# Seven waits of TensorE moved and the rotation's last sum on GpSimd, in a hybrid attention and state-space decoder block on eight cores

## The diff under test

- *Banks*: a projection's banks are free after the rotation's products and ScalarE's copy, no longer after its sum; the sum is computed by GpSimd, and the products have two sets of buffers after the first six units. GpSimd walks the attention list and issues the weights' loads between the sums.
- *Maxima*: in the innermost group's steps the differences of maxima and their exponential come one piece later, behind the copy of the outputs; the merging weights come in s4.
- *Halo*: the three columns of a convolution's halo are computed and copied ahead of the projection they belong to (the tile's last use is then the projection).
- *dt bias*: VectorE adds it ahead of its wait for the last attention result.
- *Reloads*: the stored results of the state-space part are loaded back in seven pieces behind gates 17 to 23, no longer in three behind gate 16.
- *Weights' halves*: the output projection does the first half of the columns for four token blocks, then the second half, with four buffers of residual rows.
- *Head*: x is squared into a buffer of its own, x blocks and projections are interleaved otherwise, and two weights' loads start earlier.

```diff
+        self.xjunk = carve(12288, [128, D], BF16)
...
-        self.ra = carve(57344, [128, NO], F32)
-        self.rb = carve(61440, [128, NO], F32)
+        self.ra = [carve(o, [128, NO], F32) for o in (57344, 101376)]
+        self.rb = [carve(o, [128, NO], F32) for o in (61440, 105472)]
...
-        self.xres = [carve(79872 + i * 8192, [128, D], F32) for i in range(2)]
+        self.xres = [carve(o, [128, D], F32) for o in (79872, 88064, 0, 57344)]
...
-    out += x("qr", 4) + [za[0]] + x("t", 4) + x("qrt", 5) + x("q", 6) + x("e", 4) + x("rt", 6) + x("q", 7) + x("e", 5) + x("rt", 7) + x("e", 6) + x("e", 7)
-    out += [za[1]]
-    prev = []
-    for u, ns in ((za[2], (8,)), (za[3], (9,)), (q[0], (10,)), (q[1], (11,)), (k[1], (12, 13)), (k[3], (14, 15))):
+    out += x("qr", 4) + [za[0]] + x("t", 4) + x("qr", 5) + x("q", 6) + x("e", 4) + x("r", 6) + x("qr", 7) + [za[2]]
+    out += x("t", 5) + x("t", 6) + x("e", 5) + x("t", 7) + x("e", 6) + x("e", 7)
+    prev, there = [], []
+    for u, ns in ((za[1], (8,)), (za[3], (9, 10)), (q[0], (11, 12)), (q[1], (13,)), (k[1], (14, 15)), (klo[0], ()), (k[3], ())):
         for n in ns:
             out += x("q", n)
-            if prev:
-                out += x("e", prev.pop(0))
+            if there:
+                out += x("e", there.pop(0))
             out += x("r", n)
-        for p in prev:
-            out += x("e", p)
+        for n in there:
+            out += x("e", n)
         out.append(u)
-        for n in ns:
+        there = []
+        for n in prev:
             out += x("t", n)
+            if there:
+                out += x("e", there.pop(0))
+            there.append(n)
         prev = list(ns)
         if u[0] == "qk":
             out.append(("rope",) + u[1:])
-    for p in prev:
-        out += x("e", p)
+    assert not prev
+    for n in there:
+        out += x("e", n)
+    klo = klo[1:]
...
+def turn_buffer(n):
+
+    return 0 if n < 6 else n % 2
...
+O_PIECES = [(_t, _k) for _h in range(2) for _t in range(4) for _k in (2 * _h, 2 * _h + 1)] + [(_t, _k) for _t in range(4, 8) for _k in range(4)]
+
+
+def o_bank(tb, n):
+    return (0, 4, 2, 6)[tb] + n % 2 if tb < 4 else 4 * (tb % 2) + n
...
-            if p == 16:
-
-                SP.wait_ge(*ev.at("halo mm", 7))
-                SP.wait_ge(*ev.at("YGT", 6, 7))
-                for q2 in range(2):
-                    SP.dma_start(out=m.xnT[:, q2 * 8:(q2 + 1) * 8, 0:NO], in_=m.YGT[q2 * 1024:(q2 + 1) * 1024, :].rearrange("(k p) t -> p k t", p=128),
-                                 ).then_inc(*ev.sig("yt_landed", "YT", by=16))
-                SP.wait_ge(*ev.at("taps", 7, 5, 1))
-                SP.wait_ge(*ev.at("silu", 7, 5, 1))
-                SP.wait_ge(*ev.at("tm mm", 7, 4, 1))
-                SP.wait_ge(*ev.at("tm mm", 7, 3, 1))
-                SP.wait_ge(*ev.at("hist mm", 7, 3))
-                SP.dma_start(out=m.YTb, in_=m.YGT[2048:3584, :].rearrange("(k p) t -> p k t", p=128)).then_inc(*ev.sig("ytb_landed", "YTb", by=16))
+            if p in (17, 18, 19, 20):
+
+                q4 = p - 17
+                if q4 == 0:
+                    SP.wait_ge(*ev.at("halo mm", 7))
+                    SP.wait_ge(*ev.at("YGT", 6, 7))
+                SP.dma_start(out=m.xnT[:, q4 * 4:(q4 + 1) * 4, 0:NO], in_=m.YGT[q4 * 512:(q4 + 1) * 512, :].rearrange("(k p) t -> p k t", p=128),
+                             ).then_inc(*ev.sig("yt_landed", "YT", by=16))
+            elif p in (21, 22, 23):
+
+                q4 = p - 21
+                if q4 == 0:
+                    SP.wait_ge(*ev.at("taps", 7, 3, 1))
+                    SP.wait_ge(*ev.at("silu", 7, 3, 1))
+                    SP.wait_ge(*ev.at("tm mm", 7, 3, 1))
+                    SP.wait_ge(*ev.at("hist mm", 7, 3))
+                SP.dma_start(out=m.YTb[:, q4 * 4:(q4 + 1) * 4, :], in_=m.YGT[2048 + q4 * 512:2560 + q4 * 512, :].rearrange("(k p) t -> p k t", p=128),
+                             ).then_inc(*ev.sig("ytb_landed", "YTb", by=16))
...
+    def load(tb):
+        if tb >= 4:
+            SP.wait_ge(*ev.at("o scaled", tb - 4, 1))
+        elif tb == 3:
+            SP.wait_ge(*ev.at("merged", 15))
+        SP.dma_start(out=m.xres[tb % 4], in_=m.x[(T - NO) + tb * 128:(T - NO) + (tb + 1) * 128, :],
+                     ).then_inc(*ev.sig("x_landed%d" % (tb % 4), "xres", tb, by=16))
+    load(0)
+    load(1)
+    load(2)
+    SP.dma_start(out=m.fnw_b, in_=m.fnw_d[:, :]).then_inc(*ev.sig("fnw_landed", "fnw", by=16))
+    load(3)
+    for tb in range(7):
+        store(tb, 0)
+        store(tb, 1)
+        if tb < 4:
+            load(tb + 4)
...
-            free[b0] = free[b0 + 1] = ("roped",) + it[1:]
+            free[b0], free[b0 + 1] = ("turned",) + it[1:], ("qk copy",) + it[1:]
...
-            b0 = 2 * SLOT[it]
-            wait_bank(b0, b0 + 1)
-            proj(it, wb, 16, ct, lambda kc, tt: m.xnT[:, kc, h * 1024 + tt * 512:h * 1024 + (tt + 1) * 512], b0, (0, 1))
-            free[b0] = free[b0 + 1] = ("conv copied", g, i, h)
             if i == 5:
                 wait_bank(5)
                 for kc in range(KC):
                     ins = PE.matmul(out=bank(5)[:, 256:259], lhsT=wb[:, kc, 0:128], rhs=m.xnT[:, kc, 1021:1024], start=(kc == 0), stop=(kc == KC - 1))
                 ins.then_inc(*ev.sig("halo_done", "halo mm", g))
                 free[5] = ("halo copied", g)
+            b0 = 2 * SLOT[it]
+            wait_bank(b0, b0 + 1)
+            proj(it, wb, 16, ct, lambda kc, tt: m.xnT[:, kc, h * 1024 + tt * 512:h * 1024 + (tt + 1) * 512], b0, (0, 1))
+            free[b0] = free[b0 + 1] = ("conv copied", g, i, h)
...
+    def o_proj(tb, n, k0, k1):
+        b = o_bank(tb, n)
+        if k0 == 0:
+            wait_bank(b)
+        for kc in range(k0, k1):
+            ins = PE.matmul(out=bank(b), lhsT=m.mT[:, kc, tb * 128:(tb + 1) * 128], rhs=wo_cols(m, kc, n * 512, 512), start=(kc == 0), stop=(kc == KC - 1))
+        if k1 == KC:
+            ins.then_inc(*ev.sig("projected", "proj", "o", tb, n))
+            free[b] = ("res", tb, n)
 
     PE.wait_ge(*ev.at("merged", 13))
     for n in range(4):
         PE.wait_ge(*ev.at("wo", n))
-    for tb in range(2):
-        wait_bank(4 * tb, 4 * tb + 1)
-        o_proj(tb, (0, 1), 0, 14)
+    for tb, n in O_PIECES[0:4]:
+        o_proj(tb, n, 0, 14)
     PE.wait_ge(*ev.at("merged", 15))
-    for tb in range(2):
-        o_proj(tb, (0, 1), 14, 16)
-    for n in range(4, 8):
-        PE.wait_ge(*ev.at("wo", n))
-    for tb in range(2):
-        wait_bank(4 * tb + 2, 4 * tb + 3)
-        o_proj(tb, (2, 3), 0, 16)
-    for tb in range(2, 8):
-        for n in range(4):
-            wait_bank(4 * (tb % 2) + n)
-            o_proj(tb, (n,), 0, 16)
+    for tb, n in O_PIECES[0:4]:
+        o_proj(tb, n, 14, 16)
+    for tb, n in O_PIECES[4:]:
+        if (tb, n) == (0, 2):
+            for w in range(4, 8):
+                PE.wait_ge(*ev.at("wo", w))
+        o_proj(tb, n, 0, 16)
...
-            if n >= 3:
-                A.wait_ge(*ev.at("xT", n - 3))
-            A.activation(out=m.xsb[n % 3], in_=m.xin[n % 4], func=AF.Square, accum_out=m.stat[:, n:n + 1]).then_inc(*ev.sig("x_squared", "x squared", n))
+            if n:
+                A.wait_ge(*ev.at("x squared", n - 1))
+            A.activation(out=m.xjunk, in_=m.xin[n % 4], func=AF.Square, accum_out=m.stat[:, n:n + 1]).then_inc(*ev.sig("x_squared", "x squared", n))
...
-            if g == 0:
-                A.wait_ge(*ev.at("max gaps", hb, i))
-                A.activation(out=m.ex[i % 2], in_=m.ex[i % 2], func=AF.Exp, scale=SCALE).then_inc(*ev.sig("gaps_exp", "gap exp", hb, i))
         elif kind == "s3":
             _, hb, g, i = it
             nq, w = (128, 256) if g < 2 else (64, 512)
                 A.wait_ge(*(ev.at("Od", *old) if old[1] else ev.at("merged heads", old[0], old[2])))
             A.wait_ge(*ev.at("pv", hb, g, i))
             A.activation(out=m.Ob[i % 2][0:nq, 0:w], in_=bank(6)[0:nq, 0:w], func=AF.Copy).then_inc(*ev.sig("o_out", "o out", hb, g, i))
+            if g == 0:
+                A.wait_ge(*ev.at("max gaps", hb, i))
+                A.activation(out=m.ex[i % 2], in_=m.ex[i % 2], func=AF.Exp, scale=SCALE).then_inc(*ev.sig("gaps_exp", "gap exp", hb, i))
...
-            A.wait_ge(*ev.at("proj", *it))
+            if i != 5:
+                A.wait_ge(*ev.at("proj", *it))
             if i == 5:
                 A.wait_ge(*ev.at("halo mm", g))
                 A.activation(out=xr[:, 0:3], in_=bank(5)[:, 256:259], func=AF.Copy).then_inc(*ev.sig("halo_copied", "halo copied", g))
+                A.wait_ge(*ev.at("proj", *it))
...
+            if n >= 3:
+                V.wait_ge(*ev.at("xT", n - 3))
...
-                V.wait_ge(*ev.at("roped", *QKS[n - 1][1:]))
+                V.wait_ge(*ev.at("roped", *QKS[n - 1 if n < 7 else n - 2][1:]))
+            ra, rb = m.ra[turn_buffer(n)], m.rb[turn_buffer(n)]
             for j, (ct, lo, hi) in enumerate(parts):
```

(113 more changed lines are left out.)

## The computation

```python
xn = rms_norm(h, norm_w[layer])
proj = xn @ w_in[layer]
q, k, v, z_attn, z_ssd, xbc, dt_raw, gate_logits = jnp.split(proj, split_idx, axis=-1)
q = partial_rope(q.reshape(grp), positions)      # rotates the first 32 of 128 dims
k = partial_rope(k.reshape(grp), positions)
attn = dilated_mixture_attention(q, k, v)        # 3 groups, windows (128,1), (512,4), (2048,16), merged by softmax weights
y_attn = (attn * jax.nn.silu(z_attn)) @ w_attn_br[layer]
ssd = ssd_mixer(xbc, z_ssd, dt_raw, conv_w[layer], conv_b[layer], dt_bias[layer],
                a_log[layer], d_skip[layer], ssd_norm_w[layer])   # conv of 4 taps, chunked scan, gated RMSNorm
y_ssd = ssd @ w_ssd_br[layer]
gates = jax.nn.sigmoid(gate_logits.reshape(b, s, N_BRANCHES, D_MODEL) + gate_b[layer])
merged = gates[:, :, 0] * y_attn + gates[:, :, 1] * y_ssd
h = h + merged @ w_out[layer]
return rms_norm(h, final_norm_w)
```

## The kernel as it stood

| | before |
|---|---|
| time, median of 3 | 2710.81 us |
| profiled execution | 2718.61 us, span 2717.5 us on its slowest core |
| busy, TensorE / VectorE / ScalarE / GpSimd | 2487.7 / 1596.8 / 1288.3 / 331.3 us |
| chain that ended last | TensorE 61%, VectorE 15%, issue 8%, ScalarE 7%, DMA 7% |
| TensorE's first convolution waits for the dt bias (L1407) | 11.9 us, once |
| TensorE's output projection (L970) waits for output weights | 11.2 us, once |
| TensorE idle, 0 to 60 / 60 to 130 us | 32.8 / 12.7 us |

### One profiled run, no edit

The page is one execution under the profiler, slowest core; times in us unless marked ns, Lnnn a source line. Parts: engine busy times, 40 slices in busy tenths (PEclk is TensorE's granted clock), DMA queues, the critical chain, the costliest instruction groups (busy, mean ns, idle before and its releaser), DMA issues.

```text
span 2717.5 us, 45995 instructions; the slowest of 8 cores (2687.7 to 2717.5 us)
## 1 busy us (share of the span) xinstructions
PE 2487.7 (92%) x16234; PEld 1460.5 (54%) x16234; DVE 1596.8 (59%) x2196; ACT 1288.3 (47%) x2539; POOL 331.3 (12%) x317
## 2 busy tenths in 40 slices
PE   4899889979988997999999999999999979999988
PEld 3576556655664664464646464646464634444433
DVE  4546576666558644448787878787878734111123
ACT  5624324433433455447676767676767635000012
POOL 0000000000000001001111111111111112233300
PEclk8999999989999998999999999999999989999989
DMA  9523423423423357334444444444444499577663
GB/s 244 127 39 70 73 55 64 71 58 65 79 55 74 63 71 113 71 47 90 78 87 81 86 81 86 78 90 77 91 76 91 71 207 137 132 138 139 120 164 135
DMA packets 207143, 256.41 MB, mean 94 GB/s; under 512 B 120644, under 2 KB 164932, under 8 KB 192456
## 3 DMA queue, kind: packets, MB, share of 16 engines
q0 software_dynamic: 131472, 130.30, 33.5%
q1 hardware_dynamic: 74728, 122.25, 14.5%
q10 hardware_dynamic: 720, 0.92, 0.2%
HBM read 348.33 MB, written 35.39 MB: 141 GB/s over the span
## 4 chain that ended last, share of the span: by engine, by line
PE 61%; DVE 15%; issue 8%; ACT 7%; DMA 7%; SPq 1%; DVEq 1%; POOL 1%; ACTq 0%; POOLq 0%
PE ps L680 27%; PE ps L735 9%; PE ps L721 8%; PE ps L849 6%; DVE arena L1456 4%; PE ps L970 4%; PE ps L746 2%; ACT arena L1192 2%; DMA xnT<-w_o 2%; DMA Std<-arena 1%; DVE arena L1321 1%; DVE arena L1313 1%; DVE arena L1312 1%; DVE arena L1311 1%; ACT L1192 1%
## 5 line engine op out<-in xcount | busy, mean ns | idle before, releaser
L680 PE MATMUL ps<-xnT,wbf 128*128 128x512 bf16 x4352 | 977.7, 384 | 34.5 <-DMA wbf<-wt 14.5
L680 PEld LDWEIGHTS ps<-xnT,wbf 128*128 128x128 bf16 x4352 | 423.9, 99 | 544.4 <-issue 67.0
L721 PE MATMUL ps<-xnT,wbf 128*128 128x512 bf16 (+1 forms) x2048 | 443.4, 376 | 25.1 <-DVE arena L1321 24.7
L1456 DVE SCALAR_TENSOR_TENSOR arena<-arena,cst_s 128x1024 f32<-128x1024 f32 x264 | 345.2, 1307 | 44.8 <-ACT arena L1140 25.8
L721 PEld LDWEIGHTS ps<-xnT,wbf 128*128 128x128 bf16 x2048 | 194.3, 99 | 251.1 <-issue 42.5
L735 PE MATMUL ps<-wbf,xnT 128*128 128x256 bf16 x2368 | 274.3, 278 | 21.0 <-DVE arena L1321 20.9
L735 PEld LDWEIGHTS ps<-wbf,xnT 128*128 128x128 bf16 x2368 | 254.9, 124 | 34.9 <-issue 22.7
L1580 POOL DMA_DIRECT2D wbf<-wt x145 | 111.8, 771 | 1255.4 <-PE ps L721 522.1
L849 PE MATMUL ps<-wbf,xnT 128*128 128x256 bf16 x2048 | 228.8, 273 | 0.0
L1337 DVE TENSOR_TENSOR arena<-ps,arena 128x512 f32<-128x512 f32 (+1 forms) x96 | 66.0, 687 | 254.5 <-PE ps L778 254.4
L849 PEld LDWEIGHTS ps<-wbf,xnT 128*128 128x128 bf16 x2048 | 199.1, 98 | 23.4
(11 more groups left out here) (168 smaller groups left out, 2980.5 us busy)
## 6 DMA issues: line engine op xcount, KB each, us to landing
wbf<-wt POOLq DMA_DIRECT2D x88, 1024.0 KB, 9.0
arena<-CSd SPq DMA_DIRECT2D x64, 512.0 KB, 3.9
wbf<-wt POOLq DMA_DIRECT2D x56, 512.0 KB, 7.4
arena<-x SPq DMA_DIRECT2D x24, 1024.0 KB, 8.6
Od<-arena SPq DMA_DIRECT2D x64, 128.0 KB, 2.5
arena<-Od SPq DMA_DIRECT2D x32, 256.0 KB, 3.3
Gd<-arena SPq DMA_DIRECT2D x32, 256.0 KB, 3.9
arena<-Gd SPq DMA_DIRECT2D x32, 256.0 KB, 8.6
```

The source lines that it names most:

```text
L680: ins = PE.matmul(out=bank(b0 + tt), lhsT=wb[:, kc, ct * 128:(ct + 1) * 128], rhs=rhs(koff + kc, tt), start=(first and kc == 0), stop=(las ...
L721: ins = PE.matmul(out=bank(b0 + j + n)[:, 0:t1 - t0], lhsT=wb[:, kc, ct * 128:(ct + 1) * 128], rhs=m.xnT[:, kc, t0:t1], start=(kc == 0), s ...
L1456: V.scalar_tensor_tensor(out=m.cacc[k % 2], in0=m.xraw[h][:, t:t + 1024], scalar=cst[:, C_CW + cti * 4 + t:C_CW + cti * 4 + t + 1], in1=m. ...
```

## On the chip

New time over old: 0.9885, so faster.

The kernel after the change takes 2681.53 us (median of all 4), before it took 2712.44 us beside it: a ratio of 0.9885, 95% interval 0.986 to 0.991. It is faster by 31 us, and so within 2%; 80 us were forecast. Some executions run longer because cores of a die are granted a lower clock: the ratios, and the times given with the experiments, leave them out, and comparisons of cores leave out such cores where the text says so.

What follows compares the result with a forecast made beforehand. TensorE was taken to bound the kernel, so its idle time counted: 30 + 15 + 13 + 10 + 12 + 10 + 9 = 99 us, less 20, gave about 2631 us, range 2592 to 2672 us.

Steps and rivals of the forecast that it cites:

- the sum on GpSimd: Rotation's sum in attention: should take 2.3 us on GpSimd, beside the next unit of about 7 us, so hidden.
- the strongest way to the other side: GpSimd's sums slower, scores stalled, head and reloads unchanged: some 45 us saved, 2666 us; within 2% had chance 0.20.
- the free time that was counted on: VectorE, rid of the rotation's sum, gets free time as well; no size of its own given.
- Banks: Projections in attention steps: banks come free after the products, saving about 16 x 1.86 = 30 us.
- Halo: Halo's copy no longer waits for the projection behind it: 13 of 15.1 us saved.
- Weights behind the reloads: Waits for weights, 14.5 us, fall where reload transfers crowd theirs; spreading those should take 10 us.
- Maxima: The maxima's wait blocks ScalarE's copies; TensorE's 15.0 us at the outputs' bank counted as wholly saved.
- the head: Head's transposes wait 37.8 us for scaled rows, much of it the scaling chain itself; 10 us saved.
- the dt bias: Adding the dt bias earlier takes away the 11.9 us wait, entered as 12 in the sum.
- the output weights: The output weights' halves wait 11.2 us; 9 us of it saved.
- The 20 us taken off for waits that move: Deduction of 20 us for waits only moving behind another releaser, such as VectorE's later merging of heads.

## Looking back

### Why the prediction was right and wrong

The direction was right, the size was not: 80 us were forecast and 31 came (2712.44 to 2681.53 us).

**The main cause: the sum on GpSimd was priced as hidden.** The prediction gave it 2.3 us and said that it "ought to hide" beside the next unit of about 7 us. In the trace it takes 3.41 us on average: 2.34 us where its inputs lie in one piece, as in the row that the price came from, and 3.6 to 4.1 us where they are read with a step of 16 or 4 elements. It does not hide, because the scores at the beginning of each attention step need the last sum: their wait went from 5.5 to 37.2 us, up to 8.1 us at a time, and took back more than the 20.7 us that the banks' waits lost (45.6 to 24.9 us). With only the sum given back to VectorE, and everything else of the change in place, the kernel took 2638.69 us and not 2681.53 (36 us less by the ratios to the kernel before), attention 889.2 us and not 921.2, and the scores' wait fell to 16.6 us. About 25 of these 32 us are shorter waits of TensorE, about 6 its own work, at a granted clock of 0.98 and not 0.97. The 2638.69 us lie inside the predicted range, but partly by luck: against the kernel before the head then won 15.6 us where 10 were forecast, and what lies behind attention 11.5 us where 32 were (halo, weights and output weights).

The prediction had named this as the strongest way to the other side, GpSimd's sums slower beside VectorE and the scores stalled, but priced the whole of it at 35 us beside transfers that did not improve, and gave it little weight.

**VectorE did not get the free time that was counted on.** 107.8 us of sums left it, and its busy time fell only from 1596.8 to 1542.8 us. An instruction of 128x2 elements that normally takes 0.16 us took 3.44 us when it met a GpSimd sum, and ended with it; two such lines grew by 46.7 us together. These instructions stand ahead of the next products. Sums on GpSimd whose result nothing in attention waits for, added beside VectorE's own, made attention 58 us longer on the six cores at an even clock: about 40 us are waits of TensorE, 18 its own work, at a granted clock of 0.96 and not 0.98. So holding alone costs. In the change, though, lateness was the greater part: with only the last sum of each step back on VectorE, 20.6 of the 32 us in attention returned, while the two held lines still took 65.5 us, beside 68.5. With the sum in four pieces they took 39.2 us, and attention stayed at 920.3 us on the two cores at the usual clock, where the scores still waited 33.9 us. How the other 11.4 us split is not settled.

**Banks: 30 us forecast, 20.7 measured.** Waits of 24.9 us remain, though the sum is out of them: they end with the products themselves.

**Halo: 13 us forecast, 1 measured.** The step that failed is "no longer waits for the projection": ScalarE's copy of the halo waits for VectorE's convolution taps, which free its buffer, 28.8 us before and 30.4 us after. Before, it waited for the projection once, 4.3 us. Computing the halo earlier did not move the taps. The trace of the kernel before held this row (the first; the second is of after):

```profile
ACT arena L1129 <- DVE arena L1456: 28.8, 7, 4.5
```

```profile
ACT arena L1157 <- DVE arena L1477: 30.4, 8, 4.4
```

**Weights behind the reloads: 10 us forecast, nothing came.** On the slowest core one wait of 14.0 us became four of 20.2 us in all, the longest 9.9; over the eight cores the median was 13.6 us before and 15.2 us after. The step that failed is that spreading the transfers shortens the wait: it spread the wait.

**Maxima: 15 us forecast; not shown to be this part's.** TensorE's wait at the outputs' bank, 15.0 us on the slowest core before, is gone. But it had been 0 to 15.5 us by the core, with a median of 10.3. With the maxima undone and the sum still on GpSimd it was only 1.6 us, and attention took 6 us more on cores at an even clock; with the early banks and GpSimd's sum alone on the kernel before it was at most 2.3 us. So that part of the change does away with the wait without the maxima's move. With the sum on VectorE and the maxima moved, the scores still wait 16.6 us, where they waited 5.5 us before; whether the moved maxima cause this, and what their move is worth there, was not tried.

**Right in size:** the head (10 us forecast, a size given without a sum, so in part by luck; 12 us less up to the first projection of values), the dt bias (11.9 to 0.2 us), the output weights (9 forecast, 11.2 to 3.5 us). The 20 us taken off for waits that move were about used up by halo and weights; the rest of the error was mainly the sum on GpSimd.

### What to carry to other kernels

Before work goes to GpSimd, ask who needs its last piece first, not only whether it fits beside the average unit; and take its price from a row with the same strides. Count what it does to VectorE's small instructions: here two lines of them grew by 46.7 us. Read a wait on all cores before it is counted whole: one of 15.0 us on the slowest core was 0 on another. A wait goes only if the releaser in its row is the one that the change touches: follow the releaser's own wait one step further back.

### What had not been expected of the hardware

Not every VectorE instruction was held by GpSimd's sum. The tensor-tensor additions with one operand in PSUM (L1360, 128x512) took 0.69 us on average before and after, and reductions out of SBUF (L1368) 0.69 us, none of them longer, though on the slowest core 25 and 22 instructions of these two lines began while a sum ran; a 128x2 tensor-tensor instruction with both operands in SBUF (L1388) took up to 3.48 us.

GpSimd's sum of 64x1024 took longer at a step of 4 elements of f32 (4.0 to 4.1 us) than at 16 (3.6 to 3.9 us), against 2.34 us without a step:

```profile
231.17 4.04 POOL L1631 TENSOR_TENSOR arena<-arena 64x1024 bf16<-64x1024 f32 x1 [3.75 <-DVE arena L1345]
...
249.54 2.33 POOL L1631 TENSOR_TENSOR arena<-arena 64x1024 bf16<-64x1024 f32 x1 [6.05 <-DVE arena L1345]
...
353.66 3.66 POOL L1631 TENSOR_TENSOR arena<-arena 64x1024 bf16<-64x1024 f32 x1 [16.67 <-DVE arena L1345]
```

These are, in this order, a step of 4, none and a step of 16. The Trainium skill, GPSIMD Engine Reference, section 7, Performance pitfalls for Q7 kernels, puts reads with a step over 8 bytes at about half as much again; here it was 1.5 to 1.8 times, and the smaller step was the dearer.

In four of the kernels with sums on GpSimd, single pairs of cores had a lower granted clock in attention than others in the same execution (with the sum in four pieces 0.91 beside 0.97, and 960 to 965 us beside 918 to 922), though TensorE's waits there were no longer (61 to 67 us beside 72). Why is open.
